# Stick-breaking attention: the scores of an even and an odd head issued together, every second round

## What was changed

The scores of units u and u+1 (the even and the odd head with the same key block) are issued by one call, for even u alone. Both are cut into two column halves (one part where there are only 128 columns), and the parts alternate between the row halves of the array. The call waits until ScalarE has copied out both earlier units, and it stands behind the sums of its round instead of ahead of them, in odd rounds alone. ScalarE's and VectorE's programs are the same.

```diff
--- before.py
+++ after.py
@@ -2740,12 +2740,17 @@
             samples = [pe_sample_pair(e, 1, i) for i in range(NPAIR)]
 
             def scores(u):
-                hh, j = SBU[u]
-                r0, c, n = 64 * (hh % 2), hh // 2, TP - P * j
+                c, j = SBU[u][0] // 2, SBU[u][1]
+                n = TP - P * j
                 if u >= 2:
-                    pe.wait_ge(zc_ready, u - 1)
-                pe.matmul(psum[:, u % 2, 0:n], zqk[r0:r0 + 64, 4 + c, j * P:(j + 1) * P], zqk[r0:r0 + 64, c, j * P:TP],
-                          start=True, stop=True).then_inc(zs_ready, 1)
+                    pe.wait_ge(zc_ready, u)
+                for lo in range(0, n, max(n // 2, P)):
+                    hi = lo + max(n // 2, P)
+                    for x in range(2):
+                        last = pe.matmul(psum[:, x, lo:hi], zqk[64 * x:64 * x + 64, 4 + c, j * P:(j + 1) * P],
+                                         zqk[64 * x:64 * x + 64, c, j * P + lo:j * P + hi], start=True, stop=True)
+                        if hi == n:
+                            last.then_inc(zs_ready, 1)
 
             def sums(u):
                 n = TP - P * SBU[u][1]
@@ -2772,10 +2777,10 @@
 
             scores(0)
             for u in range(len(SBU) + 4):
-                if u + 1 < len(SBU):
-                    scores(u + 1)
                 if 2 <= u < len(SBU) + 2:
                     sums(u - 2)
+                if u % 2 == 1 and u + 1 < len(SBU):
+                    scores(u + 1)
                 if u >= 5 and u % 2 == 1:
                     outputs(u - 5)
                 between(samples, u, len(SBU) + 3, DUE_C["pe"])
```

## The computation

```python
def stick_breaking_attend(q, k_all, v_all, q_start):
    ...
        z = jnp.einsum('bqhd,bkhd->bhqk', qb, kb) * scale
        ...
        log_beta = jnp.where(strict, jax.nn.log_sigmoid(z), NEG)
        log_keep = jnp.where(strict, jax.nn.log_sigmoid(-z), 0.0)
        later = lax.cumsum(log_keep, axis=3, reverse=True) - log_keep
        w = jnp.exp(log_beta + later)
        outs.append(jnp.einsum('bhqk,bkhd->bqhd', w, vb))
```

## Baseline

| | |
|---|---|
| time, median of three runs | 1871.17 us |
| span of the profiled execution | 1874.0 us |
| TensorE (PE) matmul busy, whole span | 1778.4 us, 95% |
| VectorE (DVE) / ScalarE (ACT) busy, whole span | 1134.5 us / 734.2 us |
| stage with the change, 1157 to 1302 us: PE / DVE / ACT busy | 120.41 / 95.12 / 83.87 us of 145.00 |
| one period of eight units, 1203.00 to 1236.70 us: PE / DVE / ACT busy | 30.13 / 22.69 / 19.73 us of 33.70 |
| ScalarE's copies of the scores (L2798) waited for TensorE (L2747), 1157 to 1301 us | 16.9 us, 7 times |
| TensorE's sums (L2756) waited for VectorE (L2833), 1157 to 1301 us | 14.7 us, 10 times |
| granted TensorE clock, 1157 to 1302 us | 0.90 of full |

### Its profile

One profiled execution on the slowest core, in us unless ns is written; L12 is line 12 of the kernel. 1 busy time (PEld: TensorE's weight loads), 2 busy tenths in 40 slices (PEclk: granted clock), 3 DMA queues, 4 the chain that ended last, 5 costly groups with the idle time before them and its releaser, 6 DMA issues.

```text
span 1874.0 us, 34496 instructions
## 1 busy us (share of the span) xinstructions
PE 1778.4 (95%) x13464; PEld 1612.8 (86%) x13464; DVE 1134.5 (61%) x2371; ACT 734.2 (39%) x1321; POOL 36.0 (2%) x65
## 2 busy tenths in 40 slices
PE   6889799999999999999999997888999999999997
PEld 5789455999999999999799994445999999999987
DVE  7975456568777772247524866767468777762264
ACT  5222335553332342146423333656553323341253
POOL 1300000000000000000000000000000000000000
PEclk9999788999999999999999997989999999999999
DMA  5123668313222232132131135674212222132211
GB/s 183 68 28 118 250 243 315 102 54 102 79 80 88 65 121 88 53 107 70 37 120 59 56 112 189 239 265 136 91 46 91 80 88 78 54 137 87 72 57 51
DMA packets 77949, 204.15 MB, mean 109 GB/s; under 512 B 12530, under 2 KB 14882, under 8 KB 77314
## 3 DMA queue, kind: packets, MB, share of 16 engines
q1 hardware_dynamic: 75762, 190.36, 30.3%
q0 software_dynamic: 2064, 12.06, 1.8%
HBM read 190.81 MB, written 10.40 MB: 107 GB/s over the span
## 4 chain that ended last, share of the span: by engine, by line
PE 84%; DVE 7%; ACT 3%; SPq 3%; issue 2%; DMA 1%; DVEq 0%; ACTq 0%
PE psum L412 30%; PE psum L1913 15%; PE psum L606 13%; PE psum L2313 7%; PE psum L2270 3%; PE psum L420 3%; SPq L1333 2%; PE psum L865 1%; PE psum L2463 1%; PE psum L1375 1%; PE psum L526 1%; PE psum L1350 1%; PE psum L540 1%; SPq L1317 1%; DVE sb_arena L2889 1%
## 5 line engine op out<-in xcount | busy, mean ns | idle before, releaser
L412 PE MATMUL psum<-sb_a_sb_r,sb_ring_r 128*128 128x288 f32 x1408 | 297.5, 295 | 0.0
L412 PE MATMUL psum<-sb_a_sb_r,sb_arena_r 128*128 128x288 f32 x1344 | 276.9, 297 | 0.0
L412 PE MATMUL psum<-sb_y_sb_r,sb_ring_r 128*128 128x288 f32 x960 | 263.6, 299 | 2.1 <-DVE sb_ring_r L372 2.1
L412 PEld LDWEIGHTS psum<-sb_a_sb_r,sb_ring_r 128*128 128x128 f32 x1408 | 231.5, 188 | 0.3
L372 DVE TENSOR_TENSOR sb_ring_r<-sb_ring,sb_ring_r 128x1024 fp32r<-128x1024 f32 (+1 forms) x90 | 116.2, 1294 | 175.8 <-ACT sb_ring_r L369 174.8
L412 PEld LDWEIGHTS psum<-sb_a_sb_r,sb_arena_r 128*128 128x128 f32 x1344 | 217.4, 189 | 0.0
L369 ACT ACTIVATE sb_ring_r<-sb_ring 128x1024 fp32r<-128x1024 f32 (+1 forms) x90 | 99.9, 1114 | 289.2 <-PE psum L412 172.3
L412 PE MATMUL psum<-sb_y_sb_r,sb_arena_r 128*128 128x288 f32 x704 | 207.3, 294 | 5.8 <-DVE sb_a_sb_r L372 5.7
L412 PEld LDWEIGHTS psum<-sb_y_sb_r,sb_ring_r 128*128 128x128 f32 x960 | 175.8, 190 | 3.0 <-DVE sb_ring_r L372 2.6
L369 ACT ACTIVATE sb_arena_r<-sb_ring 128x1024 fp32r<-128x1024 f32 x90 | 92.9, 1055 | 171.7 <-PE psum L412 149.6
L606 PE MATMUL psum<-sb_arena_r 128*128 128x288 f32 x960 | 156.9, 297 | 1.0 <-DVE sb_arena_r L372 0.9
(11 more groups left out here) (406 smaller groups left out, 3154.1 us busy)
## 6 DMA issues: line engine op xcount, KB each, us to landing
sb_ring<-w SPq DMA_DIRECT2D x166, 512.0 KB, 3.5
sb_ring<-wd SPq DMA_DIRECT2D x32, 704.0 KB, 4.3
sb_arena<-sb_v SPq DMA_DIRECT2D x64, 256.0 KB, 5.3
sb_arena<-moba_v SPq DMA_DIRECT2D x56, 256.0 KB, 6.7
sb_ring<-moba_k SPq DMA_DIRECT2D x32, 256.0 KB, 4.1
sb_a_sb<-moba_k SPq DMA_DIRECT2D x32, 256.0 KB, 5.5
sb_ring<-sb_k SPq DMA_DIRECT2D x32, 256.0 KB, 3.9
sb_a_sb<-sb_k SPq DMA_DIRECT2D x32, 256.0 KB, 5.2
```

Of the source, the lines that this page charges most:

```text
L412: ins = e.eng.matmul(out[:, half, :], fr(w[p][:, k, :]), fr(x[q][:, k, cols]), start=(first and k == 0 and i == 0), stop=(last and k == kb ...
```

## Expected

It took no engine as full: TensorE, ScalarE and VectorE move in lockstep, with TensorE's ordered chain deciding. +0.9 - 0.6 + 0.1, about +0.4 to +0.7 us in each of three periods, some +2 us: 1873 us, range 1867 to 1879.

## On the chip

The kernel needs nearly the same time, 0.22% more.

The change made the kernel slower by a small but clear amount: 1875.79 us (1872.23 to 1885.0, 20 runs) against 1871.96 us (1868.5 to 1879.46, 20 runs), a ratio of 1.0022 with a 95% interval of 1.0013 to 1.0032, so about +3.8 us. The two profiled executions do not show it in their spans, 1873.7 us after and 1874.0 us before. A single profile of this kernel can't: the stage's first score starts at 1157.00 us in the one and at 1155.65 us in the other, and over all eight profiles of this study between 1154.96 and 1164.51 us, although nothing ahead of it was ever changed. So the times give the size, and the traces are read within the stage.

A forecast was written before the change was run, and what follows sets the result against it.

The forecast's parts named there:

- where to look: At a round's odd unit: sums, outputs, transposes, value products in TensorE's order; joint scores lengthen this, TensorE time saved elsewhere falls into gaps.
- the 3.83 us: ScalarE's wait ended by the score behind the value products: little comes back, as the next sample keys still follow those products.
- the price of two heads' scores: On TensorE: at most about 1.0 us, taken as 0.9, for the 256-column pair; about 0.9 for 384 columns if row halves overlap.
- +0.1: The next score, 0.84 us for 384 columns, becomes a pair costing about 0.9 us if row halves overlap.
- +0.9: Both 256-column scores move between sums and outputs, onto the chain: eight 128-column passes, taken as 0.9 us per period.
- -0.6: The score behind the value products leaves the chain, 0.63 us per period.
- no measurable change: Whole kernel: time stays the same within measurement, 1873 us forecast; chance 0.50.
- Slower: Whole kernel measurably slower, most strongly through the low clock, about 1879 us; chance 0.33.
- the clock: Without the filler score the clock may rise later; pair, outputs, transposes double, +2 to 3 us per period; slower's chance 0.33.

## Review

### Why the prediction was right in its shape and short in its size

**The main cause.** In three rounds (9, 17, 25) the scores of two heads are issued together, ahead of the attention outputs and the sample's transposes in TensorE's order, and the joint call may start only when ScalarE has copied out both earlier units. The copy of the odd one stands behind the sample's exponential, an instruction of 1.1 us, in ScalarE's program. So outputs and transposes, which before could run beside that exponential and start with its end, now follow it in a row: copy 0.17 us, hand-over 0.05 us, two heads' scores 0.64 us, outputs 0.80 us, 1.66 us in all. At full clock in both kernels (short filler matmuls held it up), the transposes start 1.66 us after the exponential with the change and 0.06 us without, 1.60 us later. Of this 0.21 us comes back behind the value products. Three times 1.4 us is 4.2 us; measured were +3.8 us (1871.96 to 1875.79 us, ratio 1.0022, 1.0013 to 1.0032). With the joint call in these three rounds alone the kernel took 1875.72 us against 1872.16 us (ratio 1.0023, 1.0009 to 1.0036), the full loss. With nothing but the longer wait added to the kernel with fillers, and no work moved, the transposes started 1.01 us after the exponential.

**Right: where to look.** The prediction read the path as sums, outputs, transposes, value products in TensorE's fixed order, and said that the joint scores between sums and outputs would lengthen it and the TensorE time saved elsewhere would fall into gaps. It did: 10.4 us less TensorE time, and nothing of it in the kernel's time, while TensorE's waits for VectorE ahead of the sums grew from 14.7 to 20.4 us in the stage.

**Right: the 3.83 us.** It expected little from ScalarE's 3.83 us wait for a score behind the value products. The wait vanished and came back one step later as 3.94 us for VectorE's subtraction, which VectorE reaches only after a sample copy (L1435) that waits for TensorE's work behind those products.

**Right in part: the price of two heads' scores.** It took 0.9 us for the 256-column pair and for the 384-column pair. They took 0.64 and 0.85 us at full clock, where one such score alone took 0.63 and 0.84 us. So the overlap of the row halves, which it used as a condition for the later pair alone, holds for both; the first pair was priced 0.26 us too high, and the term "+0.1" for the later one came out as 0.01 us. The Trainium skill, TensorE: Matmul & The Clock Gate, "The mechanism", says that tiles in different row groups overlap in the array. The trace agrees: two heads' scores of 384 columns in 0.85 us, one head's in 0.84 us.

**Wrong: the step "+0.9".** The prediction charged the pair with its own duration, as if it began when the sums end. It had the diff's longer wait in front of it and did not follow it to ScalarE's program, where the awaited copy is queued behind a 1.1 us exponential. The term was 1.60 us (1.66 - 0.06) in place of 0.9 us. A test with that wait alone and no work moved gave 0.95 us; with one score moved behind the sums and no wait, 0.25 us at full clock.

**Wrong: the step "-0.6".** It took the whole 0.63 us of the score removed behind the value products. Only 0.21 us came back (12.07 to 11.86 us from the value products to the next key copy). Without that score TensorE comes to the small transposes of L1383 before VectorE has copied the value products for them (L1426), and stands idle for 0.18 us. From the start of the sums ahead of them to the start of the transposes it is 0.67 us in place of 0.33 us, and the transposes themselves last 0.06 us longer to the next start.

**The total.** +0.4 to +0.7 us per period, some +2 us, became +1.4 us per period and +3.8 us in the time. (The sum as written gives +0.4 us, 1.2 us in three periods; the +2 us is its upper end.) The forecast time of 1873 us was 2.8 us low, inside the range of 1867 to 1879 us; 0.8 us of it is the time before, 1871.17 us in three runs and 1871.96 us in twenty. The range is wide against a change of 3.8 us, so that the time fell into it says little for the steps. The likeliest case named, no measurable change, was not what happened, since the interval lies wholly above 1. Slower had a chance of 0.33, with the clock as the strongest reason for it, and the clock was not the main cause.

**The rival in the prediction, the clock.** It said that without the score that filled a gap the clock would rise later and pair, outputs and transposes would double. In one period of the profile after they did run at the low clock: those three took 1.23, 1.55 and 1.97 us, 1.7 to 1.8 times their time at full clock, and the granted clock was 0.50 from 1186.6 to 1191.2 us, against 1.00 in the same window before. That the missing score brought this about isn't shown. It isn't the main cause: with short filler matmuls that kept the clock at 1.00 the kernel with the change stood at 1877.16 us, no better than without them, while the kernel before improved to 1868.76 us. The profile before also hid the loss: two of its periods had the sums at the low clock, and the transposes were 1.25 and 1.44 us late there, close to the 1.66 us of the change.

**Open.** The kernels with fillers, with and without the change, differ by 8.4 us in the medians (1877.16 and 1868.76 us), and the path accounts for 4.2 us of it. In the trace the fillers shorten the path of the kernel with the change too (exponential to transposes 2.85 to 1.66 us in the first period, 1.77 to 0.21 us in the fourth), and its time did not improve. The kernel with pairs everywhere but in the three rounds took 1873.93 us, ratio 1.0008 (0.9991 to 1.0025); whether the pairs elsewhere cost or gain anything can't be told from that. The shares of wait and work are read from traces at full clock: the kernel with fillers and the wait alone took 1874.94 us, the one with fillers and one score behind the sums 1873.93 us, and these times (ratios 1.001, 0.9996 to 1.0023, and 1.0003, 0.9987 to 1.0018) don't separate them. In the trace of each the clock fell once in spite of the fillers.

### What to carry to other kernels

When a change joins two small pieces of work under one wait, price the wait and not only the work: find the awaited instruction in the other engine's program and see what stands ahead of it there. Work that was spread around another engine's long instruction is sheltered by it, and one wait for something behind that instruction turns all that follows into a row. Saving time on the busiest engine by share brings nothing where that engine itself waits; and where single executions scatter by more than the effect, compare intervals between the same two instructions in the traces.

### What the runs showed of the hardware

- In the profile before, the granted clock was 0.50 (1.2 GHz) from 1217 to 1223 us, after TensorE had waited 1.61 us for VectorE ahead of the sums that started at 1215.60 us; two 128x384 passes took 1.26 us there, against 0.65 us from start to next start at full clock. The fall comes at different places of the period in different periods and profiles, and in some not at all: in the first period of the same profile TensorE waited 1.63 and 2.04 us for VectorE, and the granted clock stayed at 1.00 (1178 to 1191 us). The Trainium skill, TensorE: Matmul & The Clock Gate, "HAM oscillation — how this bites in real kernels", describes waits for data after which the next work starts at the low clock. The traces agree as far as the fall at 1217 us goes; the two waits without a fall show that such a wait doesn't always bring one.
- Work that computes nothing can pay for itself: four 64-column matmuls of constants in such gaps, twelve times, held the clock at 1.00 from 1188 to 1285 us, and the kernel before became 0.2% faster (ratio 0.998, 0.9969 to 0.9992), 1868.76 us. In the kernel with the change the same fillers brought nothing that the times show, and they don't always hold the clock: in the kernels with the wait alone and with the score moved alone it fell once in each trace behind such a wait, to a granted 0.54 (1289 to 1292 us) and 0.50 (1259 to 1268 us).
- The stage begins at a moment that differed by up to 9.6 us between profiles (1154.96 to 1164.51 us) of programs that are the same up to there.
